# First feed-forward weights loaded one pass ahead, norm squares summed on VectorE, and the start of the mixer reordered

## What was changed

The weights of pass n+2 are now asked for in pass n, as soon as pass n's own have been split, so that they are there a pass ahead. In the passes the order of VectorE's and ScalarE's lists is changed: some weight splits come before the `ada_unit` steps, and the first splits of the output weights are made within the last pass. For the first four of the six norms of `mixed()`, VectorE adds the eight tiles of squares (`norm_accumulate`) and TensorE sums over the partitions once (`norm_total`) instead of eight times. Behind the output product, key side and gate side projections are cut into 48 pieces (`kq`), and pieces, own columns and the steps of the last two norms are interleaved in one list; for the last chunk each piece follows the step that makes its input. The diff, without small bookkeeping hunks:

```diff
@@ -195,10 +195,10 @@
         ks_lo = put("ks_lo", [P, DK, 2 * P], F32R)
         RAW, OW_SLOTS = 4, 4
         ks_raw = put("ks_raw", [P, 4, BANK], F32, at=kb(189))
-        OW_AT = (138, 32, 36, 132)
-        ow_hi = [put(f"ow_hi{i}", [P, BANK], F32R, at=kb(OW_AT[i])) for i in range(OW_SLOTS)]
-        ow_lo = [put(f"ow_lo{i}", [P, BANK], F32R, at=kb(OW_AT[i] + 2)) for i in range(OW_SLOTS)]
-        raw = [put(f"raw{i}", [P, BANK], F32, at=kb(OW_AT[i] + 2)) for i in range(OW_SLOTS)]
+        OW_AT = ((138, 140), (32, 34), (36, 38), (191, 196))
+        ow_hi = [put(f"ow_hi{i}", [P, BANK], F32R, at=kb(OW_AT[i][0])) for i in range(OW_SLOTS)]
+        ow_lo = [put(f"ow_lo{i}", [P, BANK], F32R, at=kb(OW_AT[i][1])) for i in range(OW_SLOTS)]
+        raw = [put(f"raw{i}", [P, BANK], F32, at=kb(OW_AT[i][1])) for i in range(OW_SLOTS)]
         kvx = put("kvx", [P, TOK], F32, at=kb(189))
         side = put("side", [P, TOK], F32)
...
@@ -409,17 +409,47 @@
         def norm_bank(q, n):
             return 6 + n % 2
 
+        SUMMED = 4
+
         def norm_sq(q, n, k):
+
+            if n < SUMMED and k == 0:
+                return q.room.rstd[:, n % 2]
             return sq_first[:, k] if n == 0 else q.room.sq[:, k % 2]
+
+        def norm_stats(n):
+
+            return n if n < SUMMED else SUMMED + (n - SUMMED) * DK
+
+        def norm_accumulate(dve, q, n, k):
+
+            w = CHUNKS[q.steps[n][1]][1]
+            dve.wait_ge(q.squared, n * DK + k + 1)
+            if k >= 2:
+                dve.wait_ge(q.summed, n * (DK - 1) + k - 1)
+            acc = norm_sq(q, n, 0)[:, 0:w]
+            dve.tensor_tensor(acc, acc, norm_sq(q, n, k)[:, 0:w], ALU.add).then_inc(q.summed, 1)
+
+        def norm_bank_claim(pe, q, n):
+            if n >= 2:
+                pe.wait_ge(q.rooted, n - 1)
+            else:
+                claim_norm(pe, n)
+
+        def norm_total(pe, q, n):
+
+            w = CHUNKS[q.steps[n][1]][1]
+            norm_bank_claim(pe, q, n)
+            pe.wait_ge(q.summed, (n + 1) * (DK - 1))
+            pe.matmul(bank[:, norm_bank(q, n), 0:w], ones[:, :], norm_sq(q, n, 0)[:, 0:w], start=True,
+                      stop=True).then_inc(q.stat, 1)
 
         def norm_sum(pe, q, n, k):
 
             w = CHUNKS[q.steps[n][1]][1]
             pe.wait_ge(q.squared, n * DK + k + 1)
-            if n >= 2 and k == 0:
-                pe.wait_ge(q.rooted, n - 1)
-            if n < 2 and k == 0:
-                claim_norm(pe, n)
+            if k == 0:
+                norm_bank_claim(pe, q, n)
             pe.matmul(bank[:, norm_bank(q, n), 0:w], ones[:, :], norm_sq(q, n, k)[:, 0:w], start=(k == 0),
                       stop=(k == DK - 1)).then_inc(q.stat, 1)
...
@@ -430,14 +460,21 @@
                 freed(act, ("y", c, k))
             else:
                 act.wait_ge(q.added, q.posts().index(c) * DK + k + 1)
-            if n * DK + k >= 2 and n:
-                act.wait_ge(q.stat, n * DK + k - 1)
+            if n < SUMMED:
+                if k == 0 and n >= 2:
+                    act.wait_ge(q.scaled, (n - 1) * DK)
+                if k and n:
+                    act.wait_ge(q.summed, n * (DK - 1) + max(k - 2, 0))
+            elif n == SUMMED and k < 2:
+                act.wait_ge(q.summed, n * (DK - 1))
+            else:
+                act.wait_ge(q.stat, norm_stats(n) + k - 1)
             act.activation(norm_sq(q, n, k)[:, 0:CHUNKS[c][1]], res[c][:, k], ACT.Square).then_inc(q.squared, 1)
 
         def norm_root(act, q, n):
 
             w = CHUNKS[q.steps[n][1]][1]
-            act.wait_ge(q.stat, (n + 1) * DK)
+            act.wait_ge(q.stat, norm_stats(n + 1))
             if n >= 2:
                 act.wait_ge(q.scaled, (n - 1) * DK)
...
@@ -827,13 +864,20 @@
                     s_high(act, n, 4)
                 if value:
                     u_high(act, n - 1, 4)
+                if n == 1:
+                    for e in (5, 6, 7):
+                        s_high(act, n, e)
                 p1(n)
                 if value:
                     silu(n, 0, 1)
                 else:
                     u_high(act, n, 0)
-                for e in (5, 6, 7):
-                    s_high(act, n, e)
+                if n > 1:
+                    for e in (5, 6, 7):
+                        s_high(act, n, e)
+                if n == H - 1:
+                    for s in range(2):
+                        y_high(act, s)
                 if n == 7:
                     cond_latent_again(act)
...
@@ -946,46 +988,53 @@
                 if value:
                     times_ctx(n - 1)
                     u_low(dve, n - 1, 3)
-                unit(0)
                 if n > 1:
                     s_low(dve, n, 3)
                     s_low(dve, n, 4)
+                unit(0)
                 if value:
                     u_low(dve, n - 1, 4)
+                if n == 1:
+                    for e in (5, 6, 7):
+                        s_low(dve, n, e)
                 c11(n)
+                if n > 1:
+                    s_low(dve, n, 5)
+                    s_low(dve, n, 6)
                 unit(1)
-                for e in (5, 6, 7):
-                    s_low(dve, n, e)
+                if n > 1:
+                    s_low(dve, n, 7)
                 if not value:
                     u_low(dve, n, 0)
                 if n + 1 < H:
                     for i in range(4):
                         s_sum(dve, n + 1, i)
+                    s_low(dve, n + 1, 0)
                 unit(2)
-                if n + 1 < H:
-                    s_low(dve, n + 1, 0)
                 u2(n)
                 u4(n)
                 c12(n)
                 if n + 1 < H:
                     s_low(dve, n + 1, 1)
+                else:
+                    for s in range(2):
+                        y_low(dve, s)
                 if not value:
                     u_low(dve, n, 1)
-                unit(3)
                 u3(n)
                 c22(n)
+                unit(3)
                 if n + 1 < H:
                     s_low(dve, n + 1, 2)
                 if not value:
                     u_low(dve, n, 2)
                 c21(n)
-            for s in range(2):
-                y_low(dve, s)
             times_ctx(H - 1)
             u_low(dve, H - 1, 3)
             u_low(dve, H - 1, 4)
 
         def first_sync(sp):
+            w1_load(sp, 2)
             ada_load(sp, 0)
             for n in range(1, H):
...
@@ -1000,8 +1049,8 @@
                 if not gate:
                     u_store(sp, n - 1, 4)
                 unit_load(1)
-                if n + 1 < H:
-                    w1_load(sp, n + 1)
+                if n + 2 < H:
+                    w1_load(sp, n + 2)
                 if gate:
                     u_store(sp, n, 0)
...
@@ -1093,11 +1142,12 @@
             c_, mh, j = Y_STEPS[s]
             if s == 0:
                 pe.wait_ge(p1_s, H - 1)
-                pe.wait_ge(u_s, adds_before(H))
             pe.wait_ge(y_w_lo, s + 1)
             pe.wait_ge(u_in[s % 4], 32 * (s // 4 + 1))
             for i in range(4):
                 m = 4 * mh + i
+                if s == 0:
+                    pe.wait_ge(u_s, adds_before(H - 1) + (1, 6, 6, 7)[i])
                 if s == 0 and i == 3:
                     pe.wait_ge(uo_s, 5 * (H // 2))
...
@@ -1135,20 +1185,22 @@
             at(B + 21, *(("ev", (1, m)) for m in range(4)))
             for k in range(DK):
                 at(B + k // 4, ("sq", (0, k)))
-                at(B + 5 + k, ("sq", (1, k)))
-                at(B + 14 + k // 2, ("sq", (2, k)))
-                at(B + 26 + k // 2, ("sq", (3, k)))
-                at(B + 3 + k, ("sc", (0, k)))
-                at(B + 24 + k // 2, ("sc", (2, k)))
-            at(B + 2, ("root", 0))
-            at(B + 13, ("root", 1), *many("h", 0, 1))
-            at(B + 18, ("root", 2))
+                at(B + 4 + k, ("sc", (0, k)))
+                at(B + 6 + k, ("sq", (1, k)))
+                at(B + 16 + k // 2, ("sq", (2, k)))
+                at(B + 28 + k // 2, ("sq", (3, k)))
             for k in range(DK + 2):
-                at(B + 14 + k, ("sc", (1, k)))
-                at(B + 32 + k // 2, ("sc", (3, k)))
+                at(B + 16 + k, ("sc", (1, k)))
+            for k in range(DK):
+                at(B + 26 + k // 2, ("sc", (2, k)))
+            for k in range(DK + 2):
+                at(B + 34 + k // 2, ("sc", (3, k)))
+            for n, x in enumerate((2, 14, 20, 32)):
+                at(B + x, ("acc", n))
+                at(B + x + 1, ("sum", n), ("root", n))
+            at(B + 17, *many("h", 0, 1))
             at(B + 24, *many("hc", 0, 1))
-            at(B + 30, ("root", 3))
-            at(B + 38, *many("owl", *range(OW_SLOTS - 1)))
+            at(B + 38, *many("owl", *range(OW_SLOTS)))
             for k in range(4):
                 at(B + 40 + k, ("sq", (4, k)))
...
@@ -1157,20 +1209,46 @@
                     order.append(("w", s + 2))
```

(140 more changed lines are left out.)

## The computation

```python
D_MODEL = 1024; SEQ = 1024; CTX_LEN = 256; D_FF = 2816
def rmsnorm(x, g):
    y = xf * lax.rsqrt(jnp.mean(xf * xf, axis=-1, keepdims=True) + EPS)
    return (y * g.astype(jnp.float32)).astype(x.dtype)
def ffn_sublayer(x, g_pre, g_post, shift, scale, gate, w_in, w_out):
    h = modulate(rmsnorm(x, g_pre), shift, scale)
    a, b = jnp.split(h @ w_in, 2, axis=-1)
    y = (jax.nn.silu(a) * b) @ w_out
    return x + MACARON_WEIGHT * gate[:, None, :] * rmsnorm(y, g_post)
...
    h_lat = ffn_sublayer(h_lat, ..., ffn1_w_in[l], ffn1_w_out[l])
    h_ctx = ffn_sublayer(h_ctx, ..., ffn1_w_in[l], ffn1_w_out[l])
    a_lat = modulate(rmsnorm(h_lat, norm_pre[l, 1]), m_lat[3], m_lat[4])
    a_ctx = modulate(rmsnorm(h_ctx, norm_pre[l, 1]), m_ctx[3], m_ctx[4])
    y_lat, y_ctx = token_mixing(a_lat, a_ctx, angles, p, not last)
    h_lat = h_lat + m_lat[5][:, None, :] * rmsnorm(y_lat, norm_post[l, 1])
    h_lat = ffn_sublayer(h_lat, ..., ffn2_w_in[l], ffn2_w_out[l])
```

## Where the time went without the edit

| | |
|---|---|
| time, median of 3 runs | 1523.47 us (1522.0 to 1523.97) |
| time of the profiled execution | 1523.94 us |
| its span on the slowest core | 1522.2 us (cores: 1496.1 to 1522.2) |
| TensorE matmul busy | 1351.6 us, 89% |
| TensorE weight load busy | 1110.1 us, 73% |
| VectorE busy | 843.1 us, 55% |
| ScalarE busy | 527.8 us, 35% |
| DMA, share of 16 engines | 49.5% |
| mean granted TensorE clock, slowest core | 0.935 |

### One profiled run, no edit

One profiled execution on the slowest core, in us unless ns is written; L12 is line 12 of the kernel. 1 busy time (PEld: TensorE's weight loads), 2 busy tenths in 40 slices (PEclk: granted clock), 3 DMA queues, 4 the chain that ended last, 5 costly groups with the idle time before them and its releaser, 6 DMA issues. The chain is left out here.

```text
span 1522.2 us, 17249 instructions; the slowest of 8 cores (1496.1 to 1522.2 us)
## 1 busy us (share of the span) xinstructions
PE 1351.6 (89%) x6606; PEld 1110.1 (73%) x6606; DVE 843.1 (55%) x1280; ACT 527.8 (35%) x819; POOL 29.7 (2%) x52
## 2 busy tenths in 40 slices
PE   4886988988988988987999998999779988878897
PEld 1475877877877877876888886887557867777785
DVE  2787577577577577676112124453552334646785
ACT  3473222223223223223111122442452234445674
POOL 0000000000000000000010000000002101000000
PEclk9997999999999999999999999999969989887899
DMA  8504455445444445446998877785140000224691
GB/s 277 173 1 152 139 166 166 152 144 157 156 155 159 158 154 158 159 152 215 288 328 260 256 215 225 227 265 167 64 132 13 1 14 1 109 85 192 228 360 63
DMA packets 93554, 246.85 MB, mean 162 GB/s; under 512 B 9888, under 2 KB 17952, under 8 KB 90528
## 3 DMA queue, kind: packets, MB, share of 16 engines
q1 hardware_dynamic: 93472, 245.74, 49.5%
HBM read 216.35 MB, written 29.36 MB: 161 GB/s over the span
## 5 line engine op out<-in xcount | busy, mean ns | idle before, releaser
L61 PE MATMUL bank<-b_hi,s_hi 128*128 128x512 f32 x620 | 247.6, 399 | 14.2 <-DVE s_lo L669 13.6
L62 PE MATMUL bank<-b_lo,s_hi 128*128 128x512 f32 x620 | 243.0, 392 | 0.0
L63 PE MATMUL bank<-b_hi,s_lo 128*128 128x512 f32 x620 | 242.3, 391 | 0.0
L61 PE MATMUL bank<-u_hi,w_hi 128*128 128x512 f32 (+1 forms) x528 | 197.0, 373 | 8.5 <-DVE w_lo L1089 6.2
L62 PE MATMUL bank<-u_lo,w_hi 128*128 128x512 f32 (+1 forms) x528 | 189.8, 360 | 0.0
L63 PE MATMUL bank<-u_hi,w_lo 128*128 128x512 f32 (+1 forms) x528 | 188.4, 357 | 0.0
L1089 DVE TENSOR_TENSOR w_lo<-w_raw,w_hi 128x512 fp32r<-128x512 f32 x88 | 60.6, 692 | 226.3 <-ACT w_hi L1083 226.2
L61 PE MATMUL bank<-bc_hi,s_hi 128*128 128x256 f32 x352 | 111.1, 316 | 47.2 <-DVE v L879 41.4
L61 PEld LDWEIGHTS bank<-b_hi,s_hi 128*128 128x128 f32 x620 | 117.7, 190 | 45.6 <-DVE s_lo L669 18.7
L348 DVE CUSTOM_DVE_ANT_0 ada_w<-ada_w,cond_context 128x1024 f32<-128x1024 f32 x80 | 97.8, 1222 | 67.9 <-DMA ada_w<-in_w_ada 67.9
L63 PEld LDWEIGHTS bank<-b_hi,s_lo 128*128 128x128 f32 x620 | 117.1, 189 | 25.0
(11 more groups left out here) (335 smaller groups left out, 2369.0 us busy)
## 6 DMA issues: line engine op xcount, KB each, us to landing
ada_w<-in_w_ada SPq DMA_DIRECT2D x80, 512.0 KB, 3.6
w_raw<-in_f_in SPq DMA_DIRECT2D x44, 512.0 KB, 5.6
w_raw<-in_f_out SPq DMA_DIRECT2D x88, 256.0 KB, 5.0
g_raw<-in_f_in SPq DMA_DIRECT2D x11, 2048.0 KB, 13.1
u_hi<-u_h SPq DMA_DIRECT2D x44, 384.0 KB, 4.3
u_lo<-u_l SPq DMA_DIRECT2D x44, 384.0 KB, 5.4
u_l<-v_r SPq DMA_DIRECT2D x55, 256.0 KB, 2.7
u_hi<-u_h SPq DMA_DIRECT2D x44, 256.0 KB, 3.2
```

The lines of the kernel that those rows point to most:

```text
L61: pe.matmul(acc, w[0], x[0], start=start, stop=False)
L62: pe.matmul(acc, w[0], x[1], start=False, stop=False)
L63: return pe.matmul(acc, w[1], x[0], start=False, stop=stop)
```

## Forecast, written ahead of the run

TensorE was taken to bound all three places, by idle time, lower clock or work. Gains of 42 (passes), 5 (seam), 17 (norms) and 24 (mixer start) sum to 88 us, so 1435 us, range 1403 to 1472.

## On the chip

New time over old: 0.9348, so faster.

The kernel took 1423.67 us after the change (median) and 1522.74 us before; the ratio is 0.9348, 95% interval 0.931 to 0.9385. One execution of the changed kernel took 1562.32 us with a whole die at a lower granted clock (0.80 to 0.81 as the mean of each of its cores, 0.96 on the other die); it is left out of the ratio. The spans of the eight cores went from 1496 to 1522 us down to 1401 to 1423 us.

The account below looks back on a forecast made before the run.

Parts of the forecast that it names:

- this chain: First FFN passes: late weights delay VectorE's multiply, TensorE waits and loses clock; earlier load removes the cause of up to 78 us.
- The feared wait: Passes: VectorE, now ahead, runs into modulation loads sharing the early weights' DMA queue; passes gain nothing, about 1530 us; slower 0.03.
- The discount: Passes: half to two thirds of 78 us counted, 42 us, as VectorE is busy 388 of 560 us and modulation weights single-buffered.
- The seam between the passes and the output product: Between first FFN passes and output product: splitting the first output weights earlier gives about 5 us.
- The norms: First four norms: single matmuls remove 20 us of TensorE, VectorE gets some 15 us of adds; 17 us remain.
- The start of the mixer: Behind the output product, 1085 to 1115 us: 19 us lost; earlier last norm and last key-side product give 24 us.

## Looking back

### Why the prediction of 1435 us held, and which of its terms were off

**The main cause.** The kernel went from 1523 to 1424 us mostly because the weights of the first FFN now arrive a pass ahead. Before, VectorE waited 95.7 us for them in 19 waits, came late to its multiply, and TensorE stood still for it and lost clock. With the early load alone the kernel took 1479 us, and with everything else but the early load 1505 us. As the mean of the cores the early load alone made the span 54 us shorter, the whole change 97 us. With the whole change TensorE was busy for all of 470 us of the passes at full clock, which is 2.4 GHz, and made 2500 matmuls; with the early load alone an undisturbed core made 2501. The prediction named this chain, and it is the right one.

**Its size was the step that was off.** The prediction found 50 us of idle TensorE and 28 us of lost clock in 560 us of the passes, 78 us in all, and counted only 42 of them, for fear that VectorE would run into its single-buffered modulation loads. All but little came back: at the rate after the change, 5.32 matmuls in a microsecond, the 2578 matmuls of those 560 us take 485 us, which is 75 less. The whole stage became 66 us shorter as the mean of the cores, and 80 us on the core that had been the slowest (634.6 us before, 554.5 after). Of the 66, some 61 come with the early load alone, on cores whose clock was not held down. The feared wait didn't grow, it shrank: VectorE waited 67.9 us for modulation weights before, 48 with the early load alone and 31 with the whole change. These are waits of an engine with slack: it is busy 374 of 470 us, and TensorE doesn't wait for it. The discount was taken from VectorE's busy share, and it should have been taken from a wait that would end on TensorE; there was none.

The loss of clock is the part that a reader of waits alone would miss: 38 us of waits for VectorE stood in the list of waits, but TensorE's clock of 0.95 in the stage and its other short waits made it twice as much. The section "HAM oscillation — how this bites in real kernels" of the page "TensorE: Matmul & The Clock Gate" in the Trainium skill tells of the same double price, the wait itself and a slow restart behind it; the trace agrees, with 0.95 before and 1.00 after.

**The seam between the passes and the output product gave nothing.** The prediction counted 5 us for splitting the first output weights within the last pass. TensorE no longer waits for that split (6.2 us on the slowest core before; the wait lay at the end of the passes, so its removal is counted in their 66 us), but it then waits for the stored activations to come back: 9.1 us for `u_lo` on the slowest core, 2.3 us before, at a DMA share of 0.88 to 0.96 over the stage's first 80 us (0.95 before). The first half of the output product became 6.4 us longer, 197 us, which takes back about what the split had given. With the early load alone it took 194 us, and with everything but the early load 198 us, so most of the loss goes with the new lists and not with the load. That TensorE exchanges one wait for the other is read from the traces; no run put the seam alone back.

**The norms came out close to the forecast.** 17 us were forecast as 20 us of removed matmuls less small delays. TensorE's time for the six norms went from 40.0 to 19.8 us, and VectorE's adds took 15.5 us where 15 were forecast. A small error in the sum: it took 7.2 us for each of the two norms of 512 columns, which is the price of the first one; the others cost 24.6 / 3 = 8.2 us. The half of the output product with these norms became 14 us shorter, and putting the matmuls back cost 16 us of the kernel's time. VectorE's added sums delay TensorE by one wait of 2.2 us.

**The start of the mixer was forecast too large.** 24 us were counted, the stage became 18.4 us shorter, and the old order in the new kernel cost 21 us. The prediction had found 19 us of lost TensorE time in its rows, which is what came back; the 5 us that it counted beyond them had no row behind them. TensorE waited 17.8 us for `ow_lo` in this stage before, 20.7 us with the old order put back, and 0.6 us after the change. Before, VectorE made the last chunk's tiles of the norm at one in 3.45 us, since each step waited 1.3 us for ScalarE's high part of another weight. These are rows of VectorE before the change, its `r_tmp` of two steps with what stood between them:

```profile
1104.81 0.75 DVE L467 SCALAR_TENSOR_TENSOR r_tmp<-res,gain_pre,r_rstd 128x512 f32<-128x512 f32 x1
1106.87 0.69 DVE L2096 TENSOR_TENSOR ow_lo<-raw,ow_hi 128x512 fp32r<-128x512 f32 x1 [1.31 <-ACT ow_hi L1780]
1107.48 0.74 DVE L475 SCALAR_TENSOR_TENSOR a_lo<-r_tmp,mods,a_hi 128x512 fp32r<-128x512 f32 x1
1108.26 0.75 DVE L467 SCALAR_TENSOR_TENSOR r_tmp<-res,gain_pre,r_rstd 128x512 f32<-128x512 f32 x1
```

and after it, with the high part made a step ahead:

```profile
1004.59 0.75 DVE L504 SCALAR_TENSOR_TENSOR r_tmp<-res,gain_pre,r_rstd 128x512 f32<-128x512 f32 x1
1005.26 0.68 DVE L2190 TENSOR_TENSOR ow_lo<-raw,ow_hi 128x512 fp32r<-128x512 f32 x1
1005.86 0.75 DVE L512 SCALAR_TENSOR_TENSOR a_lo<-r_tmp,mods,a_hi 128x512 fp32r<-128x512 f32 x1
1006.64 0.75 DVE L504 SCALAR_TENSOR_TENSOR r_tmp<-res,gain_pre,r_rstd 128x512 f32<-128x512 f32 x1
```

A tile in 2.05 us, with no wait. The stage isn't free of gaps: TensorE is busy for 53 of its 63 us.

**What the sum hid.** That the total was only 11 us from the forecast is partly luck, because errors of opposite sign met: the passes gave 66 us where 42 were forecast, the seam and the start of the mixer gave about 17 less than forecast, the norms 3 less, and 5 us came from stages that the forecast put at nothing. The forecast also spoke of the kernel's time as if all cores were alike. The time is the slowest core's, and with the early load alone that core lost 20 us to a lower clock that six others didn't have. So the early load by itself is worth about 60 us of the passes on an undisturbed core and 43 us of the kernel's time. The whole change has no such core in its profile.

**What stays open.** With the last three weight splits of pass 1 put back behind the first bank's copy and combination in the changed kernel, TensorE waits 8 us in pass 1, and four cores were granted 0.81 of the clock for 160 us behind it; the kernel took 1440 us. But with the early load and the new order of pass 1 alone, the wait was 5.0 us and two cores were held all the same. In the whole change it is 4.5 to 5.0 us and none was. So this wait alone doesn't settle it: all eight cores waited about alike each time, and only two or four were held. Which of the other edits of the lists makes the rest of the difference wasn't tried, and what picks the cores stays open.

### What to carry to other kernels

When an engine off the bottleneck waits for a load and the bottleneck then waits for that engine, price the whole chain: the bottleneck's idle time in the stage plus (1 - granted clock) times the stage, and discount it only for a wait that will end on the bottleneck itself. Here this gave 78 us, and 75 came back; for the stretches at 0.81 it would give too much, as 160 us at 19% less clock cost 20 us and not 30. Issue a load when the buffer's last reader is done with it, not when the pass before needs it. An order of work that keeps an engine from a late load is worth nothing, or less, while the load is late: the new lists without the early load made the passes 18 us longer than before.

### What the runs showed of the hardware

There was a third granted clock beside 0.50 and 1.00: 0.81. In the passes it was held for about 160 us from some 130 to 150 us on, while TensorE was fully busy, and then released with TensorE as busy as before (703 matmuls in 150 us, then 798). It came on two neighbouring cores at a time (4 and 5 with the early load alone, 2 and 3 and 6 and 7 in the changed kernel with the order of pass 1 put back) and cost each about 20 us. In one more execution with the early load alone all four cores of a die had the lower mean clock (0.931 to 0.933, the others 0.950 to 0.954).

Before the change cores 0 and 1 were held in the same way, and their passes were among the shortest (613 and 615 us, where the others took 612 to 635). Between 130 and 290 us core 0 made 744 matmuls at a clock of 0.81, and core 6, which wasn't held, made 759 at 0.95: core 0 was busy for 159 of the 160 us and core 6 for 148. Most of the slower clock went into time in which TensorE stood still on the other cores. The windows of core 0 and then of core 6:

```profile
130.00:290.00 160.00, 159.22 (x744) 138.49 (x744) 114.56 (x183) 48.18 (x83) 0.00 (x0) 0.81 0.48 161
130.00:290.00 160.00, 148.05 (x759) 127.59 (x757) 117.40 (x189) 46.90 (x83) 0.00 (x0) 0.95 0.47 155
```

The cores 6 and 7 were granted 0.81 later, in pieces between 1174 and 1336 us, and they took 12 to 14 us more than the others from the first product with `tm_hi` to the end; so this clock also comes far behind pass 1, and with TensorE busy for 145 of 160 us.

The section "Seeing it yourself" of the page "TensorE: Matmul & The Clock Gate" in the Trainium skill names this level, 13/16 of the clock, as a limit on peak current, and says that it takes a whole die once three of its cores run dense matmuls and holds while the load lasts. The level agrees. The rest differs in these traces: a pair of cores was held, the other pair of its die wasn't, the hold ended under the same load, and with the whole change all eight cores ran the passes at 1.00; the measurement decides. In the changed kernel, an order of work that lets TensorE wait 8 us in pass 1 went with the hold; that the wait causes it isn't shown.
